# Last expert of a top-2 mixture: gathered results weighted and added on GpSimd, and the output stored in six transfers

**Profile.** One profiled execution on the slowest core, in us unless ns is written; L12 is line 12 of the kernel. 1 busy time (PEld: TensorE's weight loads), 2 busy tenths in 40 slices (PEclk: granted clock), 3 DMA queues, 4 the chain that ended last, 5 costly groups with the idle time before them and its releaser, 6 DMA issues.

```text
span 1657.4 us, 24129 instructions
## 1 busy us (share of the span) xinstructions
PE 1599.2 (96%) x9192; PEld 1372.7 (83%) x9192; DVE 1275.4 (77%) x1339; ACT 1037.4 (63%) x1040; POOL 250.7 (15%) x289
## 2 busy tenths in 40 slices
PE   8979999998989998999999999999999999999997
PEld 8845999998879986888888888888888888888876
DVE  6894565546686635699898888888889888888897
ACT  5552543335754345577777777777777777777764
POOL 5021311203248642220000000000000000000200
PEclk9989999999999998999999999999999999999999
DMA  9552453853431023699999999999999999999993
GB/s 308 176 166 79 153 203 119 324 201 114 153 128 34 1 65 116 240 356 404 410 392 379 372 395 373 375 397 372 387 386 364 392 379 369 395 380 361 403 388 135
DMA packets 154634, 461.85 MB, mean 279 GB/s; under 512 B 10161, under 2 KB 21587, under 8 KB 154511
## 3 DMA queue, kind: packets, MB, share of 16 engines
q1 hardware_dynamic: 144906, 428.60, 69.2%
q0 software_dynamic: 8560, 29.24, 5.2%
q10 hardware_dynamic: 1088, 2.93, 0.6%
HBM read 443.12 MB, written 17.84 MB: 278 GB/s over the span
## 4 chain that ended last, share of the span: by engine, by line
PE 81%; DVE 11%; ACT 4%; issue 2%; POOL 2%; DVEq 0%; POOLq 0%; ACTq 0%
PE bank L2956 18%; PE bank L2937 12%; PE bank L2930 12%; PE bank L2932 12%; PE bank L1109 6%; PE bank L1113 5%; PE bank L1122 5%; DVE weight_lo L618 3%; ACT weight_hi L615 2%; PE bank L2704 1%; PE bank L2907 1%; PE bank L2688 1%; PE bank L2506 1%; POOL weight_lo L686 1%; PE bank L2752 1%
## 5 line engine op out<-in xcount | busy, mean ns | idle before, releaser
L618 DVE TENSOR_TENSOR weight_lo<-weight_ring,weight_hi 128x2048 fp32r<-128x2048 f32 (+1 forms) x352 | 795.1, 2276 | 195.4 <-ACT weight_hi L615 178.1
L615 ACT ACTIVATE weight_hi<-weight_ring 128x2048 fp32r<-128x2048 f32 (+1 forms) x358 | 678.9, 1905 | 314.1 <-PE bank L1122 136.9
L2930 PE MATMUL bank<-weight_hi,h_lo 128*128 128x512 f32 x896 | 288.7, 392 | 0.1
L2932 PE MATMUL bank<-weight_hi,h_hi 128*128 128x512 f32 x896 | 286.4, 389 | 0.0
L2937 PE MATMUL bank<-weight_lo,h_hi 128*128 128x512 f32 x896 | 240.1, 390 | 1.2 <-DVE weight_lo L618 1.2
L2937 PEld LDWEIGHTS bank<-weight_lo,h_hi 128*128 128x128 f32 x896 | 168.0, 188 | 37.3 <-DVE weight_lo L618 2.5
L2932 PEld LDWEIGHTS bank<-weight_hi,h_hi 128*128 128x128 f32 x896 | 168.2, 188 | 34.9
L2930 PEld LDWEIGHTS bank<-weight_hi,h_lo 128*128 128x128 f32 x896 | 166.9, 188 | 33.8 <-DVE h_lo L2200 0.4
L618 DVE TENSOR_TENSOR weight_lo<-work,weight_hi 128x2048 fp32r<-128x2048 f32 x48 | 110.0, 2291 | 22.8 <-ACT weight_hi L615 22.8
L2956 PE MATMUL bank<-weight_lo,h_hi 128*128 128x512 f32 x448 | 120.3, 390 | 1.8 <-DVE weight_lo L618 1.8
L2956 PE MATMUL bank<-weight_hi,h_lo 128*128 128x512 f32 x448 | 121.5, 393 | 0.0
(11 more groups left out here) (550 smaller groups left out, 2044.3 us busy)
## 6 DMA issues: line engine op xcount, KB each, us to landing
weight_ring<-in_moe_wg SPq DMA_DIRECT2D x104, 1024.0 KB, 7.2
weight_ring<-in_moe_wd SPq DMA_DIRECT2D x104, 1024.0 KB, 7.6
weight_ring<-in_moe_wu SPq DMA_DIRECT2D x80, 1024.0 KB, 7.5
work<-in_moe_wu SPq DMA_DIRECT2D x32, 1024.0 KB, 7.4
weight_ring<-in_w_in_o SPq DMA_DIRECT2D x8, 2048.0 KB, 8.8
weight_ring<-in_ffn_wg SPq DMA_DIRECT2D x5, 2048.0 KB, 9.0
weight_ring<-in_ffn_wu SPq DMA_DIRECT2D x5, 2048.0 KB, 7.8
weight_ring<-in_ffn_wd SPq DMA_DIRECT2D x5, 2048.0 KB, 9.5
```

Of the source, the lines that this page charges most:

```text
L615: return SC.activation(whi[:, p % SPLIT, 0:size], src, ACT.Copy).then_inc(sig("hi_done"), 1)
L618: V.tensor_tensor(wlo[:, p % SPLIT, 0:size], src, whi[:, p % SPLIT, 0:size].bitcast(F32), ALU.subtract)\
L2930: PE.matmul(out, hte_l[:, j, :], hi[:, jj, cols], start=j == 0, stop=False)
L2932: PE.matmul(out, hte_h[:, j, :], hi[:, jj, cols], start=False, stop=False)
```

**Timings so far.**

- time, median of 3 runs (lowest to highest): 1659.54 us (1658.13 to 1661.01)
- the profiled execution's own time, its span: 1659.01 us, 1657.4 us
- TensorE, VectorE, ScalarE, GpSimd busy in the span: 96%, 77%, 63%, 15%
- granted TensorE clock, mean: 0.985
- output bytes move: from about 1653.2 to 1656.3 us; one last packet near 1656.5 us

**Reference program.**

```python
def moe_swiglu(h, router_w, wg, wu, wd):
    logits = (h @ router_w).astype(jnp.float32)
    top_v, top_i = lax.top_k(logits, TOP_K)
    gates = jax.nn.softmax(top_v, axis=-1)
    comb = jnp.sum(jax.nn.one_hot(top_i, N_EXPERTS, dtype=jnp.float32) * gates[..., None], axis=-2)
    out = jnp.zeros_like(h)
    for e in range(N_EXPERTS):
        out = out + comb[..., e:e + 1].astype(h.dtype) * swiglu(h, wg[e], wu[e], wd[e])
    return out
...
        xp = xp + moe_swiglu(rmsnorm(xp, ln_ffn_o[i]), router_w[i], moe_wg[i], moe_wu[i], moe_wd[i])
```

**Patch.**

`add_taken` and its calls go from VectorE. GpSimd, behind its six gathers, multiplies the six gathered tiles by their gates in place and then adds them to `acc`; VectorE waits for that ahead of `add_up`. The output goes out in six transfers, two column halves in three tiles, each behind the `add_up` operation that completes it. `SyncE` waits for them at the end; the second pass, where it is taken, writes the output once more.

```diff
@@ sync
+            y_tiles = [O["y_prompt"][0, t0:t0 + n, :] for t0, n in TOK[0:TT]] + [O["y_sample"].rearrange("b t d -> (b t) d")]
+            for hf in range(YC):
+                cols = slice(hf * CHUNK_COLS, (hf + 1) * CHUNK_COLS)
+                for i, (t0, n) in enumerate(TOK):
+                    sp.wait_ge(*at("added", NTT * YC + hf * NTT + i + 1))
+                    sp.dma_start(y_tiles[i][:, cols], acc[0:n, i, cols]).then_inc(sig("y_written"), 16)
             sp.wait_ge(*at("flag", 1))
             with sp.If(sp.value_load(count_i[0:1, 0:1], min_val=0, max_val=T) > CAP):
...
-            sp.wait_ge(*at("y_ready", 1))
-            sp.dma_start(O["y_prompt"][0].rearrange("(t p) d -> p t d", p=P), acc[:, 0:TT, :]).then_inc(sig("y_written"), 16)
-            sp.dma_start(O["y_sample"].rearrange("b t d -> (b t) d"), acc[0:TS, TT, :]).then_inc(sig("y_written"), 16)
-            sp.wait_ge(*at("y_written", 32))
+                sp.wait_ge(*at("y_ready", 1))
+                for i, (t0, n) in enumerate(TOK):
+                    sp.dma_start(y_tiles[i], acc[0:n, i, :]).then_inc(sig("y_written"), 16)
+                sp.wait_ge(*at("y_written", 16 * (YC + 1) * NTT))
+            sp.wait_ge(*at("y_written", 16 * YC * NTT))
@@ gpsimd
                     gp.indirect_dma_start(y_taken[k][i][0:n, :], None, y_of.rearrange("e c d -> (e c) d"),
                                           bass.IndirectOffsetOnAxis(take_i[0:n, k, i:i + 1], 0)).then_inc(sig("y_taken"), 16)
+            gp.wait_ge(*at("y_taken", 16 * 2 * NTT))
+            for k in range(2):
+                for i, (t0, n) in enumerate(TOK):
+                    y = y_taken[k][i][0:n, :]
+                    GP.tensor_tensor(y, y, gates[0:n, i, k:k + 1].broadcast_to([n, D]), ALU.mult).then_inc(sig("taken_scaled"), 1)
+            for k in range(2):
+                for i, (t0, n) in enumerate(TOK):
+                    gp.wait_ge(*(at("taken_added", i + 1) if k else at("taken_scaled", 2 * NTT)))
+                    GP.tensor_tensor(acc[0:n, i, :], acc[0:n, i, :], y_taken[k][i][0:n, :], ALU.add).then_inc(sig("taken_added"), 1)
@@ vector
-            def add_taken(m):
-
-                dve.wait_ge(*at("y_taken", 16 * 2 * NTT))
-                k, i = divmod(m, NTT)
-                n = TOK[i][1]
-                link(V.scalar_tensor_tensor(acc[0:n, i, :], y_taken[k][i][0:n, :], gates[0:n, i, k:k + 1], acc[0:n, i, :],
-                                            ALU.mult, ALU.add))
...
-                    if last_one and 0 <= n - e_at["u", 2, 0] < 2 * NTT:
-                        add_taken(n - e_at["u", 2, 0])
...
-            dve_expert(NE - 1, False, last_one=True, n_c=0)
+            dve_expert(NE - 1, False, n_c=0)
+            dve.wait_ge(*at("taken_added", 2 * len(TOK)))
             for hf in range(YC):
                 add_up(0, NE - 1, hf)
             with dve.If(longest > CAP):
+                dve.wait_ge(*at("y_written", 16 * YC * NTT))
...
-            V.memset(spare[:, 6:7], 0.0).then_inc(sig("y_ready"), 1)
+                V.memset(spare[:, 6:7], 0.0).then_inc(sig("y_ready"), 1)
```

More of the change, by code:

```diff
@@ L111, in program @@
               ("ones_made", 1), ("constants", 2), ("padding_made", 1), ("norm0_sum", KD - 1), ("spread_steps", 2), ("spread_made", 1), ("query_padding", 1), ("masked", 2), ("norm1_sum", KD - 1), ("ffn_scaled", NF),
-              ("zeros_made", 1), ("far_made", 1), ("norm2_sum", KD - 1), ("levels", 1), ("columns_cleared", 1), ("on_gated", HC), ("norm3_sum", KD - 1))
+              ("zeros_made", 1), ("far_made", 1), ("norm2_sum", KD - 1), ("levels", 1), ("columns_cleared", 1), ("on_gated", HC), ("norm3_sum", KD - 1), ("taken_scaled", 2 * len(TOK)), ("taken_added", 2 * len(TOK)))
         order("tensor_steps",
@@ L2223, in slot_numbers, with dve_expert @@
                 V.tensor_copy(take_i, take_f).then_inc(sig("slots"), 1)
-            def add_taken(m):
-                dve.wait_ge(*at("y_taken", 16 * 2 * NTT))
-                k, i = divmod(m, NTT)
-                n = TOK[i][1]
-                link(V.scalar_tensor_tensor(acc[0:n, i, :], y_taken[k][i][0:n, :], gates[0:n, i, k:k + 1], acc[0:n, i, :],
-                                            ALU.mult, ALU.add))
-            def dve_expert(it, more, first=False, last_one=False, n_c=None):
+            def dve_expert(it, more, first=False, n_c=None):
                 for n, (kind, c, part) in enumerate(order_e):
```

**Predicted.** It took TensorE as the limit in the last expert as long as VectorE keeps up, with GpSimd's work hidden: 1659.5 - 2.7 (VectorE's relief) - 2.6 (stores in pieces) = 1654.2 us, range 1652.3 to 1657.5.

**After the run.** The kernel needs nearly the same time, 0.39% more.

The changed kernel takes 1665.55 us (median of 7 runs, 1663.68 to 1666.65) against 1659.24 us for the kernel before (7 runs): a ratio of 1.0039, 95% interval 1.0027 to 1.0050. It is slower by 6.3 us; 1654.2 us was forecast.

A forecast was written before the change was run, and what follows sets the result against it.

The forecast's parts named there:

- The two gains: Last expert and output at the end: 2.7 us from VectorE without the six additions, 2.6 us from storing in pieces.
- It is hidden.: GpSimd's twelve operations after the last gather end near 1590 us, 1628 at worst, before the final additions at 1648.
- The opposite way that the prediction named: From 1559 to 1591 us GpSimd and VectorE slow each other, TensorE waits 26 us: about 1680 us; slower 0.06.
- What GpSimd's operations take: Twelve operations on 1024 columns: about 2.5 us each, about 30 us in all; by the slowest row about 69 us.
- VectorE's relief: Last expert, 1591 to 1624 us: without the six additions on VectorE, TensorE stops waiting for low parts; 2.7 us back.
- The stores: At the end, half of the output moves during the final additions, 256 KB and 16 KB follow; 2.6 us saved.

**Why the prediction was wrong.**

It forecast 1654.2 us by three steps: VectorE without the six weighted additions gives TensorE 2.7 us back; GpSimd's work is hidden, since it ends long before its sums are needed; the stores in pieces save 2.6 us. The kernel got slower, 1665.55 against 1659.24 us, and the step that failed is the second. The two gains, 5.3 us in the forecast, came to 6.2 us when neither engine weighted and added; GpSimd's twelve operations, put at nothing, cost 12.5 us.

**"It is hidden."** GpSimd did end in time, at 1600.6 us, with the final additions beginning at 1656.6. But it was judged only by when its result is needed, not by what it does to its neighbour on the way. While GpSimd multiplied and added, VectorE's subtractions, each of which makes the low part of one piece of weights from two operands in SBUF, took 3.8 to 4.2 us on average in place of 2.29. Thirteen of them took 19.9 us more, and as TensorE needs one every 2.72 us, one step of the last expert (from one group of TensorE's transposes to the next) went from 33.55 to 47.25 us. That is the main cause of the measured outcome: 13.7 us lost. With GpSimd's operations alone, and the stores as they were, the kernel took 1669.82 us against 1658.71; with the operations left out and all else as changed, 1652.51 us. With GpSimd kept about as busy by 48 fills, which only write, it took 1652.38 us and the low parts 2.29 us. With twelve multiplications by a column, which read one tile each, it took 1653.16 us (1660.40 before, on another chip); the low parts took up to 3.12 us, and TensorE lost nothing. So it is GpSimd's reading of two operands that costs here, not its being at work, and not the stores or the gathers.

The trace shows how: ends of GpSimd's and VectorE's instructions alternate, 2.15 to 2.25 us apart during the additions, each waiting for a whole instruction of the other; and a low part that had begun 0.83 us before GpSimd's first operation kept its 2.29 us, while GpSimd waited. The Trainium skill says the same on the page "SBUF — State Buffer", section "Who interferes with whom": a VectorE instruction with two inputs in SBUF contends with a GpSimd instruction that reads SBUF, not with one that only writes it, and the second one to come is blocked until the first is done. The traces agree: 4.48 us for a low part beside the additions, 2.29 beside the fills, and 0.68 us, as ever, for VectorE's operations with one operand in PSUM. Beside the operations that read one tile the low parts are held up too, but by 0.8 us at most, although GpSimd's records there last 3.1 to 6.0 us.

**The opposite way that the prediction named**, that the two engines slow each other, is what happened; its chance was put at 0.06 and its price at 26 us of waiting, about 1680 us. It named the right mechanism at too high a price: it let VectorE lose 30 us, with 3.7 us to spare. A low part loses about 1.7 us to a multiplication and 2.2 us to an addition, and in the lengthened step VectorE was busy 47.25 us in place of 29.63, 17.6 more; its pauses took up 3.9, and 13.7 were left. The chance was too low: the rows that it used show no stretch in which both engines read SBUF at the same time, so they gave no ground to call the work hidden.

**What GpSimd's operations take.** 2.5 us for 1024 columns was somewhat high for the work itself: the ends in the timeline leave about 1.75 us for a multiplication and 2.25 us for an addition, some 24 us for the twelve. Recorded are 3.7 to 4.4 us on average, since the waits for VectorE are in the records; the twelve take 49.1 us in place of the 30 forecast.

**VectorE's relief** was there, and larger than forecast: the next step went from 32.05 to 28.11 us, 3.9 us in place of 2.7. The forecast summed TensorE's idle time in a window, 2.7 us; the distance between the same transposes in both traces counts also the matmuls recorded longer behind a wait (TensorE busy 29.31 us in that step before, 28.11 after), 1.2 us more.

**The stores** saved 2.0 us (9.08 to 7.05 us from the first final addition to the end), with them alone 2.1 in the trace and 2.9 us in the time, 1655.85 against 1658.71. 2.6 were forecast. From the end of the last addition, at 1660.57 us, to the end of the span 3.0 us pass, though the last transfer moves only 16 KB; the forecast left about 2.5. Whether the branch that SyncE now reaches only behind the stores has a part in that was not tried.

**What to carry to other kernels.**

That work moved to GpSimd ends in time does not make it free: look for what VectorE does meanwhile, and if those are operations with two inputs in SBUF, count every GpSimd operation with two inputs as a turn taken from VectorE. Fills, or operations that read one tile, cost this kernel nothing. The form of the instruction matters too: the same product of a tile and a column lengthened a low part by about 1.7 us as an operation on two tensors, with the column spread over the tile, and by 0.8 us at most with the column given as a scalar operand. Putting the work where VectorE reads PSUM or has pauses is the other way out; it was not tried here. Ask also what there is to gain: with the stores in pieces and the additions left on VectorE the kernel took 1655.85 us, with no additions at all 1652.51, so moving them anywhere could save 3.3 us at most. To measure a stretch, compare the distance of the same instruction in two traces rather than summing idle time.

**What was not expected of the hardware.**

Operations of GpSimd that read one operand of 1024 columns (a multiplication by a column) were recorded at 3.1 to 6.0 us, 4.6 on average, longer than those with two (3.2 to 4.5, 4.1 on average), yet cost VectorE at most about 0.8 us each, and the kernel nothing: 1653.16 us. Often two low parts ended within one record of GpSimd, while beside two-operand operations the turns alternated strictly. Each low part that was longer ended 0.4 us behind the end of a GpSimd record, not a whole low part behind it, so VectorE does not wait there for the end of the record. Why the order of turns differs, and what part of a one-operand operation holds VectorE up, was not settled.
